# The first ConvFFN's up projection as seven block products instead of eight, with its operands on other engines

## The diff under test

Feature columns of the up projection are taken in 22 units of 256 (the weights A, two by two blocks of 512 x 128) against the normed activations B (two by two blocks of 512 x 258). Instead of eight block products per unit there are seven, by Winograd's form of Strassen's scheme: with a11, a12, a22 and four sums s1 to s4 of weight blocks, against b11, b21, b22 and four sums t1 to t4. VectorE makes the four weight sums of each unit and adds the seven products up; the low halves of all seven operands, and of the down projection, are GpSimd's (but for three in unit 0). The t sums need activations that already hold the norm's factor, so they are normed, summed and split once before unit 0. From unit 2 on, two down products (512 of K each) stand between the up products of a unit; the feature blocks go in chunks of 2, 4, 4, 4, 4, 4, and eight down products are left for the end.

```diff
-PANELS = 50
 IN0, OUT0 = 4, 14
-CHUNKS = ((0, 8, 16), (8, 8, 28), (16, 6, 40))
...
+UNITS = NF
+CHUNK_F = (2, 4, 4, 4, 4, 4)
+CHUNK_AT = [sum(CHUNK_F[:g]) for g in range(len(CHUNK_F) + 1)]
+DOWNS = KD * len(CHUNK_F)
+DOWN_FROM = CHUNK_F[0]
+TAIL = 2 * (UNITS - DOWN_FROM)
...
+def downs_of(u):
+
+    return (2 * (u - DOWN_FROM), 2 * (u - DOWN_FROM) + 1) if u >= DOWN_FROM else ()
+
+
+FFN0 = []
+for _u in range(UNITS):
+    FFN0.append(("U", _u))
+    if downs_of(_u):
+        FFN0.append(("D", downs_of(_u)[0] // 2))
+FFN0 += [("D", _j) for _j in range(TAIL // 2, DOWNS // 2)]
...
+def unit_operands(u):
+
+    d = [("D", j) for j in downs_of(u)]
+    return [("a11", u), ("a12", u)] + d[:1] + [(s, u) for s in ("s1", "s2", "s3", "s4")] + d[1:] + [("a22", u)]
+
+
+OPERANDS = []
+for _g in range(FF0):
+    OPERANDS += [(_g, h) for h in range(4)]
+F0 = len(OPERANDS)
+for _u in range(UNITS):
+    OPERANDS += [(UP["D", i // 2] if what == "D" else UP["U", i], (what, i)) for what, i in unit_operands(_u)]
+OPERANDS += [(UP["D", d // 2], ("D", d)) for d in range(TAIL, DOWNS)]
+F1 = len(OPERANDS)
...
 def on_vector(n):
 
-    return PANEL_OF[n] < 4 or PANEL_OF[n] > L0
+    if F0 <= n < F1:
+        return OPERANDS[n][1] in (("a12", 0), ("s1", 0), ("s3", 0))
+    return PANEL_OF[n] < 4 or PANEL_OF[n] > L0 or n in (F0 - 2, F0 - 1)
...
+        first_half, second_half = slice(0, HALF), slice(HALF, TOK)
+        b_hi = {"b11": hh[:, 0:4, first_half], "b21": hh[:, 4:8, first_half], "t1": hh[:, 0:4, second_half], "b22": hh[:, 4:8, second_half],
+                "t2": by_block(c2r[:, 0:B4K]), "t3": by_block(c2r[:, 2 * B4K:3 * B4K]), "t4": by_block(scrr[:, 3124:3124 + B4K])}
+        b_lo = {"b11": hl[:, 0:4, first_half], "b21": hl[:, 4:8, first_half], "t1": hl[:, 0:4, second_half], "b22": hl[:, 4:8, second_half],
+                "t2": by_block(c2r[:, B4K:2 * B4K]), "t3": by_block(prr[:, 0:B4K]), "t4": by_block(sqr1[:, 0:B4K])}
+        T_AT = 8 * TOK + 2048
+        h11, h21, h12, h22 = E[:, 0:4, first_half], E[:, 4:8, first_half], E[:, 0:4, second_half], E[:, 4:8, second_half]
+        b_src = {"b11": h11, "b21": h21, "b22": h22, "t1": by_block(Ef[:, T_AT:T_AT + B4K]), "t2": by_block(Ef[:, T_AT + B4K:T_AT + 2 * B4K]),
+                 "t3": h12, "t4": h21}
...
+            def up_product(n, bank, b):
+
+                low_ready(pe, n)
+                for k in range(4):
+                    for a, hs in ((0, (b_hi[b], b_lo[b])), (1, (b_hi[b],))):
+                        for x in hs:
+                            last = mm(PS[:, bank, 0:HALF], part(n, a, 512)[:, P * k:P * k + P], x[:, k, :],
+                                      start=(k == 0 and a == 0 and x is hs[0]), stop=(k == 3 and a == 1))
+                done(n, last)
...
+            def up_unit(u):
+
+                d = downs_of(u)
+                if u:
+                    pe.wait_ge(up_a, UA + 2 * u)
+                else:
+                    pe.wait_ge(dense_free[0], ffn_uses("out", 6))
+                    pe.wait_ge(dense_free[2], ffn_uses("out", 7))
+                    pe.wait_ge(hl_ok, HL_BASE[2] + 1)
+                up_product(AT["a11", u], 0, "b11")
+                if u:
+                    pe.wait_ge(up_b, UB + 2 * u)
+                else:
+                    pe.wait_ge(hl_ok, HL_BASE[2] + 2)
+                up_product(AT["a12", u], 1, "b21")
+                if d:
+                    down_product(d[0])
+                if u:
+                    pe.wait_ge(up_d, UD + u)
+                else:
+                    pe.wait_ge(hl_ok, HL_BASE[2] + 3)
+                up_product(AT["s1", u], 3, "t1")
+                pe.wait_ge(up_a, UA + 2 * u + 1)
+                if u == 0:
+                    pe.wait_ge(h2_ok, 3)
+                up_product(AT["s2", u], 0, "t2")
+                if u:
+                    pe.wait_ge(up_c, UC + 3 * u)
+                else:
+                    pe.wait_ge(hl_ok, HL_BASE[2] + 4)
+                up_product(AT["s3", u], 2, "t3")
+                pe.wait_ge(up_b, UB + 2 * u + 1)
+                if u == 0:
+                    pe.wait_ge(h2_ok, 4)
+                up_product(AT["s4", u], 1, "b22")
+                if d:
+                    down_product(d[1])
+                pe.wait_ge(up_c, UC + 3 * u + 2)
+                if u == 0:
+                    pe.wait_ge(hl_ok, HL_BASE[2] + 5)
+                up_product(AT["a22", u], 2, "t4")
             def ffn():
-                i = 0
-                for c, (f0, nf, j0) in enumerate(CHUNKS):
-                    for f in range(nf + KD // 2):
-                        for m in range(2):
-                            k = 2 * (f - nf) + m
-                            pe.wait_ge(dense_free[ffn_bank(i)], ffn_uses("ffn", i) - 1)
-                            if k < 0:
-                                given = (lambda k: pe.wait_ge(hl_ok, HL_BASE[3])) if i == 0 else None
-                                fm_piece(4 * (IN0 + j0 + f) + 2 * m, (ffn_bank(i), ffn_bank(i) + 1), (hh, hl), given)
-                            elif k >= 0:
-                                ready = (lambda k: pe.wait_ge(act_ok, f0 + k + 1)) if k == 0 else None
-                                fm_piece(4 * (IN0 + j0 + f) + 2 * m, (ffn_bank(i), ffn_bank(i) + 1), (act_hi, act_lo), ready)
-                            i += 1
-
-
+                for u in range(UNITS):
+                    up_unit(u)
+                for d in range(TAIL, DOWNS):
+                    down_product(d)
...
             def memory_values_next():
-                for n in range(72, 80):
+                split()
+                act.wait_ge(mixf_ok, 3)
+                rstd_into(rstd[:, 0, :], ("ffn", 0), D, [B4, B5], cuts(FULL))
+                for n in range(F0 - 3, F0):
                     split()
-                    if n in (72, 74):
-                        ffn_high(n - 72)
-                        ffn_high(n - 71)
-                    if n == 73:
-                        act.wait_ge(mixf_ok, 3)
-                        rstd_into(rstd[:, 0, :], ("ffn", 0), D, [B4, B5], cuts(FULL))
+                b_high("b11", h_ok, 3)
+                b_high("b21", h_ok, 4)
+                split()
+                split()
+                b_high("t1", h_ok, 5)
+                split()
+                b_high("t2", h_ok, 6)
...
+            def up_unit(u):
+
+                p = u // 2
+                d = downs_of(u)
+                quarter_done(act, AT["a11", u])
+                if u:
+                    act.wait_ge(up_a, UA + 2 * u)
+                copy(e1, PS[:, 0, 0:HALF]).then_inc(up_a, 1)
+                after_product(AT["a11", u])
+                if u % 2 == 0 and u:
+                    act_high(u - 1)
+                if u == 0:
+                    b_high("b22", h2_ok, 2)
+                    b_high("t3", h_ok, 7)
+                after_product(AT["a12", u])
+                if u == 0:
+                    b_high("t4", h_ok, 8)
+                if u % 2:
+                    act.wait_ge(up_c, UC + 3 * u)
+                    conv_centre(u)
+                if d:
+                    after_product(AT["D", d[0]])
+                if u % 2:
+                    conv_silu(u - 1)
+                after_product(AT["s1", u])
+                after_product(AT["s2", u])
+                if u % 2:
+                    conv_silu(u)
+                after_product(AT["s3", u])
+                after_product(AT["s4", u])
+                if u % 2 == 0:
+                    act.wait_ge(up_b, UB + 2 * u + 2)
+                    conv_centre(u)
+                if d:
+                    after_product(AT["D", d[1]])
+                if u % 2:
+                    act_high(u - 1)
+                after_product(AT["a22", u])
+
             def ffn():
-                i, base = 0, 40
-
-                def act_hi_of(f, f0, i):
-                    act.wait_ge(dense_free[ffn_bank(i)], ffn_uses("ffn", i))
-                    copy(act_hi[:, f - f0, :], sg[f % 2][:, 0:TOK]).then_inc(acthi_ok, 1)
...
+            def b_low(b, count):
+
+                dve.wait_ge(bhi_ok, count)
+                tt(b_lo[b], b_src[b], b_hi[b], ALU.subtract).then_inc(hl_ok, 1)
+
+            def weight_sum(u, i):
+
+                g = UP["U", u]
+                if i == 1:
+                    dve.wait_ge(*panel_in(g))
+                    if u == 1:
+                        dve.wait_ge(piece_done, F0 // 2)
+                out = lambda j: sum_at(u, j - 1).rearrange("p (k n) -> p k n", n=P)
+                a, b, op = {1: (quarter(g, 2, 1), quarter(g, 2, 2), ALU.add), 2: (out(1), quarter(g, 1, 1), ALU.subtract),
+                            3: (quarter(g, 1, 1), quarter(g, 2, 1), ALU.subtract), 4: (quarter(g, 1, 2), out(2), ALU.subtract)}[i]
+                tt(out(i), a, b, op).then_inc(sum_ok, 1)
+                if i in (1, 3):
+                    dve.wait_ge(sum_ok, 4 * u + i)
...
             def memory_values_next():
 
-                ffn_low(7)
```

(192 more changed lines are left out.)

190 lines of the change are left out of this document (84 added, 106 removed).

## What the kernel has to compute

```python
D_MODEL = 1024; D_FF = 2816; FFN_CONV = 3

def conv_ffn(h, conv_prev, w_up, conv_w, conv_b, w_down):
    L = h.shape[1]
    up = h @ w_up                                   # w_up: 1024 x 5632
    gate, val = up[..., :D_FF], up[..., D_FF:]
    ext = jnp.concatenate([conv_prev.astype(gate.dtype), gate], axis=1)
    acc = conv_b
    for t in range(FFN_CONV):
        acc = acc + ext[:, t:t + L] * conv_w[t]
    y = (jax.nn.silu(acc) * val) @ w_down           # w_down: 2816 x 1024
    return y, ext[:, ext.shape[1] - (FFN_CONV - 1):]

# in layer_tail:
#   y, conv_new = conv_ffn(rmsnorm(x, g_ffn), conv_prev, w_up, conv_w, conv_b, w_down)
#   return x + y, conv_new
```

## Baseline

| what | value |
|---|---|
| median of 3 runs | 907.78 us (907.6 to 927.77) |
| profiled execution, time | 908.57 us |
| its span on the slowest core (core 2) | 906.8 us |
| spans of the 8 cores | 897.7 to 906.8 us |
| TensorE busy | 859.5 us, 95% |
| VectorE busy | 403.2 us, 44% |
| ScalarE busy | 316.4 us, 35% |
| GpSimd busy | 314.5 us, 35% |
| the chain that ended last | TensorE 85%, VectorE 4%, DMA 3%, ScalarE 3% |
| largest line of that chain | L553, 54% |
| L2468, GpSimd's low halves | 204 of them, 1341 ns mean |

### Its profile

The page is one execution under the profiler, slowest core; times in us unless marked ns, Lnnn a source line. Parts: engine busy times, 40 slices in busy tenths (PEclk is TensorE's granted clock), DMA queues, the critical chain, the costliest instruction groups (busy, mean ns, idle before and its releaser), DMA issues.

```text
span 906.8 us, 14843 instructions; the slowest of 8 cores (897.7 to 906.8 us)
## 1 busy us (share of the span) xinstructions
PE 859.5 (95%) x6296; PEld 721.2 (80%) x6296; DVE 403.2 (44%) x672; ACT 316.4 (35%) x567; POOL 314.5 (35%) x262
## 2 busy tenths in 40 slices
PE   4889999998999999999999999999997898999998
PEld 3778867877999999999999999999965776323342
DVE  3755655457462444312444312445643977113330
ACT  4654543374364333222333322334512323111110
POOL 1552222247466444444444444443501012100000
PEclk9999999999999999999999999999996799999999
DMA  8752112123329522222222233222419654999993
GB/s 252 238 154 84 47 48 64 34 79 117 116 94 282 161 92 87 84 85 85 91 87 94 93 94 94 82 71 82 144 51 306 218 192 146 333 317 313 313 313 123
DMA packets 85668, 130.49 MB, mean 144 GB/s; under 512 B 4805, under 2 KB 54119, under 8 KB 83298
## 3 DMA queue, kind: packets, MB, share of 16 engines
q1 hardware_dynamic: 82386, 111.46, 38.9%
q0 software_dynamic: 2672, 17.04, 5.6%
q10 hardware_dynamic: 544, 1.05, 0.4%
HBM read 126.54 MB, written 3.02 MB: 143 GB/s over the span
## 4 chain that ended last, share of the span: by engine, by line
PE 85%; DVE 4%; DMA 3%; ACT 3%; issue 2%; POOL 2%; SPq 1%; ACTq 0%; DVEq 0%; POOLq 0%
PE PS L553 54%; PE PS L939 8%; PE PS L592 8%; PE PS L948 4%; DMA E<-w_mem_kv 2%; PE PS L577 1%; PE PS L510 1%; DMA wring<-w_in_sb 1%; PE PS L1118 1%; POOL prod L2475 1%; PE PS L1063 1%; PE PS L519 1%; PE PS L683 1%; DVE xT L2238 1%; PE PS L699 1%
## 5 line engine op out<-in xcount | busy, mean ns | idle before, releaser
L2468 POOL TENSOR_TENSOR parts_r<-wring,parts_r 128x512 fp32r<-128x512 f32 (+1 forms) x204 | 273.1, 1341 | 335.7 <-ACT parts_r L1277 335.5
L553 PE MATMUL PS<-hh_r,parts_r 128*128 128x258 f32 x1984 | 376.3, 289 | 10.2 <-DVE parts_r L1764 6.7
L553 PEld LDWEIGHTS PS<-hh_r,parts_r 128*128 128x128 f32 x1984 | 315.5, 193 | 14.6 <-issue 12.8
L553 PE MATMUL PS<-hl_r,parts_r 128*128 128x258 f32 x992 | 264.8, 287 | 0.0
L1277 ACT ACTIVATE parts_r<-wring 128x512 fp32r<-128x512 f32 (+1 forms) x224 | 138.5, 622 | 354.0 <-PE PS L553 300.6
L553 PEld LDWEIGHTS PS<-hl_r,parts_r 128*128 128x128 f32 x992 | 191.1, 193 | 2.1 <-issue 1.9
L553 PE MATMUL PS<-E_r,parts_r 128*128 128x258 f32 x1248 | 152.8, 283 | 0.7 <-DVE E_r L2184 0.7
L553 PEld LDWEIGHTS PS<-E_r,parts_r 128*128 128x128 f32 x1248 | 151.7, 189 | 1.1 <-DVE E_r L2184 0.9
L2118 DVE TENSOR_TENSOR xT<-xT,PS 128x516 f32<-128x516 f32 x32 | 22.2, 692 | 102.2 <-PE PS L553 102.2
L592 PE MATMUL PS<-parts_r,wring_r 128*128 128x512 f32 x192 | 49.1, 416 | 14.4 <-DVE parts_r L1764 12.0
L2207 DVE TENSOR_TENSOR scr<-scr,rstd 128x516 f32<-128x516 f32 x22 | 28.8, 1311 | 75.2 <-ACT scr L1607 75.2
(11 more groups left out here) (411 smaller groups left out, 945.2 us busy)
## 6 DMA issues: line engine op xcount, KB each, us to landing
wring<-w_ffn_up SPq DMA_DIRECT2D x26, 1024.0 KB, 6.7
wring<-w_ffn_down SPq DMA_DIRECT2D x12, 1024.0 KB, 6.7
wring<-w_in_gla SPq DMA_DIRECT2D x8, 1024.0 KB, 6.9
wring<-w_out SPq DMA_DIRECT2D x8, 1024.0 KB, 7.5
wring<-w_in_sb SPq DMA_DIRECT2D x8, 1024.0 KB, 7.4
wring<-w_mem_kv SPq DMA_DIRECT2D x5, 1024.0 KB, 6.3
E<-w_ffn_up SPq DMA_DIRECT2D x5, 1024.0 KB, 16.4
chunk<-w_ffn_up SPq DMA_DIRECT2D x4, 1024.0 KB, 16.3
```

The costliest lines, as they stand in the source:

```text
L553: last = mm(PS[:, banks[c], 0:w], part(n, a, 512)[:, P * k:P * k + P], x(kk)[:, o:o + w] if callable(x) else x[:, kk, o:o + w], start=(q = ...
L2468: gp.tensor_tensor(part_as(n, 1, src, w), src, part_as(n, 0, src, w), ALU.subtract).then_inc(wlo_ok, 1)
```

## Timing with the edit

Run time went up by 3.0%.

The changed kernel takes 937.58 us (median of 10 runs, 933.06 to 1003.62) against 907.96 us for the kernel before in the same rounds: the ratio is 1.030, with a 95% interval of 1.0268 to 1.0333. It is slower by some 30 us. Executions in which the cores of one or both dies show a lower granted clock (983 us and more for the changed kernel) are left out of the ratio.

The account below looks back on a forecast made before the run. The prediction took TensorE to bound the changed stage: 31.7 us saved on matmuls, less 11 for waiting in the units, 12 at the start and 1 at the end, about 8 us gained, so 900 us, range 885 to 918.

Parts of the forecast that it names:

- its term for this waiting: Units of the up projection: GpSimd's low halves and VectorE's operations exclude each other, 0.5 us on each of 22 units, 11 us.
- the 12 us for the start: Before unit 0's last product: weight sums, norming and activation sums make it end near 296 us instead of 284.
- What is saved: Up projection on TensorE: 264 matmuls fewer at 0.12 us each, 31.7 us gained.
- shared time: Per unit: nine low halves at about 1.15 us plus some eight VectorE operations at about 0.6 us, 15 us.
- The unit was taken as 15.8 us of TensorE's work: Each unit: TensorE needs 15.8 us, for 84 + 48 matmuls.
- The end: End of the stage: the shorter down products leave VectorE behind by perhaps 1 us.
- The way named as the strongest to the other side: Units: full mutual exclusion, each takes its old 17.3 us or more, saving gone, 922 us; slower by over 2%: 0.13.

## Review

### Why the prediction was wrong

The prediction was 900 us, a gain of 8, with 885 to 918 us as the range, and the kernel takes 937.58 us, a loss of 30. The main cause of the measured outcome is that VectorE's operations with two operands in SBUF and GpSimd's low halves wait for each other, and VectorE's list grows so long by it that TensorE waits for its sums. With GpSimd's low halves cut to four columns and nothing else changed, the kernel took 895.88 us, 41.7 us less, and a weight sum 686 ns instead of 1268. The step of the prediction that failed is its term for this waiting, 0.5 us in each unit, and with it the 12 us for the start.

- **What is saved, 264 matmuls fewer at 0.12 us each, 31.7 us: right.** With the low halves, the weight sums and the activations' preparation all cut short, the kernel took 881.3 us, within 5.2 us of 907.8 less 31.7.
- **That GpSimd and VectorE hold each other off: right in kind, and this is the term that failed in size.** The prediction put 0.5 us of waiting on each of 22 units, 11 us, because it had 15 us of shared time in a unit of 15.8. Against 0.12 us per matmul, units 1 to 21 lost 4.1 + 15.5 + 16.2 = 35.8 us. Three things in the prediction's working bear on that. First, the shared time was too small: nine low halves stood in it at 1.15 us where the trace before had 1.29, and eight VectorE operations at 0.6 us where there are nine. With the durations measured beside short low halves (four weight sums at 0.69, two convolution taps at 0.75, the activation's low half at 0.69, the product of gate and value at 0.70, the sum over four columns at 0.16, together 5.8 us) and nine low halves at 1.29 it is 17.4 us (an estimate), more than TensorE's 15.8. Second, it was weighed against TensorE's time as if only its total counted; but VectorE works through its list in order, and bank releases stand in it behind convolution taps and weight sums. Its busy time per unit is 14.7 us in the changed kernel (235.0 us in 16 units), less than 15.8, and TensorE waited all the same; with the low halves cut short it is 9.7. Third, the sum over four columns was not counted, and it is stretched as well, from 163 to 1132 ns.
- **The unit was taken as 15.8 us of TensorE's work throughout: wrong.** Unit 1 has no down products (10.1 us) and units 2 to 5 have half-sized ones (13.0 us). The work of VectorE and GpSimd does not shrink as much: units 2 to 5 took 16.84 us on average, the later ones 16.85. Five of 22 units lost 19.6 us. A part of that is TensorE's clock behind the waits, granted at 0.91 over 306 to 387 us; with a shorter start and a clock of 0.94 there, units 2 to 5 took 16.05 us.
- **The start: right in kind, too small.** 12 us were predicted for the weight sums, norm products and activation sums ahead of unit 0's last product; 22.5 were lost, 17.3 of them TensorE's waits, and the clock was granted at 0.79 over 274 to 306 us. With that preparation cut short unit 0's last product started 13.9 us earlier, the clock stayed at 1.00, and the kernel took 924.1 us. The prediction priced each operation over four blocks (258x4) at 1.2 us, which is what the first norm product took, 1.24; the second, beside GpSimd's, took 3.40. So the mutual waiting, counted in the units, was left out at the start. So was that the old stage's last two weight operands wait behind the new sums (6.3 us), and that the clock falls behind such waits.
- **The end:** 1 us predicted, 3.9 lost.
- **The way named as the strongest to the other side** had each unit back at its old 17.3 us and the start's loss left, 922 us. That is the way it went, with units at 16.85 us. But 17.3 us is the old stage spread evenly over 22 units; in the changed kernel the first six units hold less of TensorE's work and eight down products come behind the last, and the start was dearer, so that even this was 15.6 us too low. Its chance, 0.13 for slower by over 2%, was much too small: the shared time stood at 15 of 15.8 us in the prediction's own sum.

The Trainium skill states the rule behind the main cause on the page "SBUF — State Buffer": a VectorE instruction with two inputs in SBUF contends with a GpSimd instruction that reads SBUF (section "Who interferes with whom"), and whichever starts first holds the shared pair for the whole instruction, while the other blocks fully (section "SBUF: two separate sides"). The traces agree: the sum over four columns took 665 ns on average beside full low halves and 157 ns beside short ones, and sums with one operand in PSUM stayed at 682 to 692 ns. By that rule alone each of VectorE's two-input operations should be priced with part of a 1.29 us low half, however narrow it is.

### What to carry to other kernels

When work moves onto GpSimd and VectorE together, count VectorE's instructions that read two operands from SBUF, the tiny ones too, and add to each the wait for whatever GpSimd is in; then ask of VectorE's list in order when each bank release comes, not whether the busy shares fit. Here a scheme that trades matmuls for element-wise sums had its stretched list shorter than TensorE's time in the average unit, and still did not pay; ask for clearly shorter in the shortest unit. And what the scheme needs prepared once has to be ready before TensorE arrives: here nothing hid it at the start, and the idle time cost clock as well.

### What the runs showed of the hardware that was not expected

- How little the size of a VectorE operation counts beside a busy GpSimd: a sum over four columns took 163 ns with GpSimd busy for 47% of the stage (179.9 of 383 us) in the kernel before, and 1132 ns at 79% (213.1 of 270 us) in the changed one.
- TensorE's clock fell behind waits of a few microseconds, but their length does not tell when. In the changed kernel waits of 3.8, 3.6 and 3.6 us stood ahead of 319, 353 and 387 us, the first matmul behind each took 0.58 us, and the granted clock was 0.50 over 320 to 324 us, the lower of the two levels (1.2 and 2.4 GHz); over 300 to 400 us its mean was 0.90. With the weight sums cut short a wait of 2.3 us had 0.58 us behind it as well. But with the activations' preparation cut short the first matmul behind a wait of 3.2 us, at 305 us, took 0.39 us, as behind waits of 0.7 us, and the clock stayed at 1.00 from 304 to 312 us. With the low halves cut short, with no such wait, the clock was 1.00 over 300 to 400 us, and waits of about 1 us, from 400 us on in the changed kernel, left it at 1.00. The page "TensorE: Matmul & The Clock Gate" of the Trainium skill, section "What's actually happening", names just these two levels, with idleness as the way to the lower one; the traces agree.
- TensorE's own rate does not suffer from products of 12 matmuls into a single bank: with the low halves cut short a unit of 132 matmuls took 15.85 us, 0.12 us each, as with pieces of 48 before.
